# A mixture-of-experts round whose last two items share one phase: gates and ups of both, then downs of both

### What is the reference?

```python
def hier_moe(h, router_g, router_gb, router_e, router_eb, w_gate, w_up, w_down):
    ...                                   # top-1 group, top-2 experts in it: combine (tokens x 16)
    y = jnp.zeros((n_tok, d), jnp.float32)
    for e in range(N_EXPERTS):            # 16 experts, hidden width 512
        he = jax.nn.silu(t @ w_gate[e]) * (t @ w_up[e])
        y = y + combine[:, e:e + 1] * (he @ w_down[e]).astype(jnp.float32)
    return y.astype(h.dtype).reshape(bsz, seq, d)
```

### What was edited?

SyncE's loop over a round's later items takes four at a time, not two, and loads the last two as gate, up, gate, up, down, down. TensorE's item is cut into two functions, one for gates, ups and transposes and one for the downs; for the last two items (6 and 7) it calls the first function for both, then the second for both. The scatter of item 6 moves from the transposes of item 7 to between the two halves of item 7's downs. Item 7's heT gets a home of its own in xT, as item 6's is then still in use. ScalarE's and VectorE's parts on the down products are moved accordingly.

```diff
+        def heT_part(i, c, cols):
+            if i == PAIRS - 1:
+                return xT[:, c // 2, c % 2 * P + cols.start:c % 2 * P + cols.stop]
+            return heT[:, c, cols]
...
-                with sp.Fori(first + 4, last, 2) as g0:
+                with sp.Fori(first + 4, last, 4) as g0:
                     for o in range(2):
                         load_gate(g0 + o, o)
                         load_up(g0 + o)
                         load_down(g0 + o)
+                    for o in range(2):
+                        load_gate(g0 + 2 + o, o)
+                        load_up(g0 + 2 + o)
+                    for o in range(2):
+                        load_down(g0 + 2 + o)
...
                     act.wait_ge(he_turned.sem, he_turned.item(g0, i, 1))
+                    if i == PAIRS - 1:
+                        act.activation(xT[:, 0:2, 0:2 * P], psum[:, 0, :].rearrange("p (a n) -> p a n", a=2), ACT.Copy).then_inc(heT_ready.sem, 1)
+                        return
...
                         item(g0, i)
+                        if i < PAIRS - 2:
+                            round_sums(g0, i)
...
+                    for i in range(PAIRS - 2, PAIRS):
+                        round_sums(g0, i)
...
-                def item(g0, i):
+                def gate_up(g0, i):
...
-                    if i > 0:
+                    if 0 < i < PAIRS - 1:
                         scatter(g0, i - 1, (0,))
...
-                    if i > 0:
+                    if 0 < i < PAIRS - 1:
                         scatter(g0, i - 1, (1,))
...
                     pe.wait_ge(heT_ready.sem, heT_ready.item(g0, i, 1))
-                    for b in range(2):
+
+                def down(g0, i, parts=(0, 1)):
+
+                    for b in parts:
...
-                        item(g0, i)
+                        gate_up(g0, i)
+                        if i < PAIRS - 2:
+                            down(g0, i)
...
+                    down(g0, PAIRS - 2)
+                    down(g0, PAIRS - 1, (0,))
+                    scatter(g0, PAIRS - 2)
+                    down(g0, PAIRS - 1, (1,))
                     scatter_last(g0, PAIRS - 1)
...
-                    if i > 0:
+                    if 0 < i < PAIRS - 1:
                         add_items(g0, i - 1)
...
                         item(g0, i)
-                    add_items(g0, PAIRS - 1)
+                        if i < PAIRS - 2:
+                            split_sums(g0, i)
+                    for i in range(PAIRS - 2, PAIRS):
+                        split_sums(g0, i)
+                        add_items(g0, i)
```

More of the change, by code:

```diff
@@ L684, in item, with round_sums @@
                         copy_pick(g0, i + 1)
+                def round_sums(g0, i):
                     for n, summed_up in ((0, y_summed.item(g0, i, 1)), (1, downed.item(g0, i, 2))):
@@ L1090, in item @@
                                 for e in range(2):
-                                    ins = pe.matmul(psum[e * SLOTS:(e + 1) * SLOTS, 2 + n, :], heT[:, c, e * SLOTS:(e + 1) * SLOTS],
+                                    ins = pe.matmul(psum[e * SLOTS:(e + 1) * SLOTS, 2 + n, :], heT_part(i, c, slice(e * SLOTS, (e + 1) * SLOTS)),
                                                     down_w[:, e, c, n * COLS:(n + 1) * COLS], start=(c == 0), stop=(c == HC - 1))
@@ L1491, in item, with split_sums @@
                                             ALU.mult).then_inc(xT_ready_d.sem, 2 if q == 0 else 1)
+                def split_sums(g0, i):
                     for n in range(2):
```

### Where does the old version spend its time?

One profiled execution on the slowest core, in us unless ns is written; L12 is line 12 of the kernel. 1 busy time (PEld: TensorE's weight loads), 2 busy tenths in 40 slices (PEclk: granted clock), 3 DMA queues, 4 the chain that ended last, 5 costly groups with the idle time before them and its releaser, 6 DMA issues.

```text
span 714.6 us, 9124 instructions
## 1 busy us (share of the span) xinstructions
PE 670.8 (94%) x3452; PEld 384.6 (54%) x3452; DVE 308.9 (43%) x605; ACT 191.9 (27%) x342; POOL 16.3 (2%) x29
## 2 busy tenths in 40 slices
PE   6998999999999999998999989999999999999984
PEld 5877778733543543542388768785353453453431
DVE  3479886711331321321474798865131331231224
ACT  3438434311201201201154445442111111111102
POOL 3000000200000000000020000000000000000000
PEclk9999999999999999999999999999999999999998
DMA  9974039999999999999986330898999999999991
GB/s 334 341 276 168 1 137 389 372 421 404 422 406 394 422 421 421 421 421 421 402 285 223 130 118 30 328 389 338 424 403 423 403 423 415 421 422 419 421 414 63
DMA packets 46026, 240.95 MB, mean 337 GB/s; under 512 B 3457, under 2 KB 3649, under 8 KB 21281
## 3 DMA queue, kind: packets, MB, share of 16 engines
q1 hardware_dynamic: 44800, 238.21, 82.8%
q0 software_dynamic: 1040, 2.04, 1.1%
q10 hardware_dynamic: 144, 0.13, 0.1%
HBM read 239.32 MB, written 1.05 MB: 336 GB/s over the span
## 4 chain that ended last, share of the span: by engine, by line
PE 74%; DMA 10%; DVE 8%; ACT 4%; issue 2%; SPq 1%; DVEq 0%; PEldq 0%; ACTq 0%
PE psum L1059 28%; PE psum L746 14%; PE psum L1091 14%; DMA up_w<-in_w_up 7%; PE psum L1043 4%; DMA down_w<-in_w_in 3%; PE psum L1004 3%; PE psum L766 2%; ACT xT L671 1%; PE psum L973 1%; DVE scores L1200 1%; PE psum L1071 1%; PE psum L914 1%; PE psum L731 1%; DVE scores L1182 1%
## 5 line engine op out<-in xcount | busy, mean ns | idle before, releaser
L746 PE MATMUL psum<-piece_hi,hT_part 128*128 128x512 f32 x416 | 130.2, 394 | 3.4 <-ACT gate_b L611 1.5
L1059 PE MATMUL psum<-up_w,xT 128*64 128x512 f32 x512 | 113.3, 594 | 4.9 <-DMA up_w<-in_w_up 4.9
L1091 PE MATMUL psum<-down_w,scores 128*64 128x512 f32 x512 | 113.5, 595 | 0.6 <-ACT scores L680 0.6
L746 PEld LDWEIGHTS psum<-piece_hi,hT_part 128*128 128x128 f32 x416 | 76.7, 188 | 21.0 <-issue 5.8
L746 PE MATMUL psum<-piece_lo,hT_part 128*128 128x512 f32 x208 | 81.2, 391 | 0.0
L1059 PEld LDWEIGHTS psum<-up_w,xT 128*64 128x64 f32 x512 | 37.7, 137 | 76.7 <-issue 68.2
L1091 PEld LDWEIGHTS psum<-down_w,scores 128*64 128x64 f32 x512 | 36.6, 137 | 64.7 <-issue 63.1
L1495 DVE TENSOR_TENSOR y_lo<-psum,y_hi 128x512 fp32r<-128x512 f32 x32 | 22.1, 691 | 110.9 <-ACT y_hi L687 110.9
L1059 PE MATMUL psum<-gate_a,xT 128*64 128x512 f32 x256 | 56.6, 593 | 1.2 <-DMA gate_a<-in_w_gate 1.2
L1059 PE MATMUL psum<-gate_b,xT 128*64 128x512 f32 x256 | 56.4, 593 | 0.0
L1474 DVE SCALAR_TENSOR_TENSOR work<-work,psum 128x512 f32<-128x512 f32 x16 | 11.0, 687 | 100.8 <-ACT work L678 100.8
(11 more groups left out here) (234 smaller groups left out, 763.2 us busy)
## 6 DMA issues: line engine op xcount, KB each, us to landing
up_w<-in_w_up SPq DMA_DIRECT2D x32, 2048.0 KB, 13.7
down_w<-in_w_down SPq DMA_DIRECT2D x64, 1024.0 KB, 11.7
gate_b<-in_w_gate SPq DMA_DIRECT2D x32, 1024.0 KB, 13.0
gate_a<-in_w_gate SPq DMA_DIRECT2D x32, 1024.0 KB, 15.9
up_w<-in_w_in SPq DMA_DIRECT2D x6, 2048.0 KB, 13.4
down_w<-in_w_in SPq DMA_DIRECT2D x4, 2048.0 KB, 21.3
down_w<-in_w_out SPq DMA_DIRECT2D x4, 2048.0 KB, 7.8
up_w<-in_w_in SPq DMA_DIRECT2D x4, 1024.0 KB, 8.4
```

Of the source, the lines that this page charges most:

```text
L746: ins = pe.matmul(o, src[a][:, c, t * P:(t + 1) * P], w[b][:, c, :], start=(c == 0 and n == 0), stop=(c == DC - 1 and n == len(parts) - 1))
L1059: ins = pe.matmul(psum[e * SLOTS:(e + 1) * SLOTS, bank, :], xT[:, c, k:k + SLOTS], w[:, e, c, :], start=(c == 0), stop=(c == DC - 1))
L1091: ins = pe.matmul(psum[e * SLOTS:(e + 1) * SLOTS, 2 + n, :], heT[:, c, e * SLOTS:(e + 1) * SLOTS], down_w[:, e, c, n * COLS:(n + 1) * COLS ...
```

### What were the times without the change?

| what | value |
| --- | --- |
| time, median of 3 runs | 716.33 us |
| time of the profiled execution, its span | 716.53 us, 714.6 us |
| TensorE busy | 670.8 us (94%) |
| VectorE, ScalarE busy | 308.9 us (43%), 191.9 us (27%) |
| moved by DMA | 240.95 MB, mean 337 GB/s |
| gates and ups of one item on TensorE (chain) | 13.75 us |
| downs of one item on TensorE (chain) | 6.92 to 7.13 us |
| gated product he on VectorE (L1477) | 747 ns |
| four transposes of it (L1071) | 0.47 us |
| copy of heT on ScalarE (L680) | 597 ns |
| scatter of one item on TensorE (L1043), two halves | 1.13 + 1.18 us |

### What happened to the run time?

New time over old: 1.0173, so slower.

| | before | after |
| --- | --- | --- |
| time, median of 5 runs each | 716.33 us (715.28 to 720.13) | 728.94 us (728.34 to 731.7) |
| time of the profiled execution, its span | 716.53, 714.6 us | 728.34, 726.4 us |

The ratio is 1.0173, 95% interval 1.0138 to 1.0207: slower by 1.7%, some 12.6 us. The direction was forecast; the time lies above the range of 718 to 725.5.

The account below looks back on a forecast made before the run. The prediction took transfers, not TensorE, to bound the kernel late in a round. Losses of 3.3 us in the second layer and about 2.2 in the first gave 716.3 + 5.5 = 721.8 us, range 718 to 725.5.

Parts of the forecast that it names:

- The end is set by transfers, with nothing to win: Late in a round: transfers, not TensorE, bound the kernel; the new order can win almost nothing, any hole is paid in full.
- The hole: Before item 7's downs, second layer: queue dry near 686.6 us, load out at 688.0, first half lands at 695.8, not 693.3.
- The clock: First half of item 7's downs, after the wait: 3.6 us of products on TensorE, with no term for a lower clock.
- The scatter between the halves: Between the halves of item 7's downs: 2.3 us of scatter for item 6 that used to fill a wait, to 701.7.
- The second layer in sum: End of the second layer's round: TensorE ends at 705.3 us instead of 701.9, 3.3 us later.
- The first layer: End of the first layer's round: transfers trail by 1.8 us more, the hole is smaller and the loss about 2.2 us.
- Nothing downstream absorbs it: After the rounds' ends: no later work takes up the loss, so the whole 5.5 us reaches the kernel's time.

### Why the prediction had the right mechanism and a size less than half of the measured one

The main cause of the 12.6 us is that item 7's down weights had to wait for item 6's downs, which used the same buffer. This wait left a hole of 4.4 us in transfers that were otherwise full, made TensorE stand 4.09 us, and let its granted clock fall to half for the work that followed. With item 7's down weights loaded into another free buffer, and everything else as in the change, the kernel took 720.03 us, 1.0031 times the kernel before, where the change as it was took 728.94, 1.0173 times; on the chains 9.0 of the 13.0 us that the two rounds' ends had lost came back.

- **The end is set by transfers, with nothing to win.** Right. Before the change the last weights landed just as TensorE came to them: at 351.18 us in the first layer, where their products began at 351.22, and at 698.2 in the second, where they began at about 698.4. With the free buffer, and so without the hole, the kernel is still not faster; there it is the scatter between the halves of item 7's downs that keeps the end late, and no longer the last weights.
- **The hole.** The place was right, the size was not. The prediction had the queue run dry at 686.6 us, the load of item 7's first half go out at 688.0 and land at 695.8, 2.5 us later than before. In the second layer, less the 4.6 us by which the stretch began later, the queue ran dry when forecast (at 686.9, as the window from 690 to 692 moved 77% of its time), but the load went out at 690.3: 3.3 us after the queue ran dry, not 1.4. The step that failed was to let TensorE run through item 7's gates and ups without a wait, with 2.1 us for gating, transposes and copy. In the trace the second half of the ups waited for its weights (they ended 1.2 us later than forecast), the chain took 2.56 us (688.07 to 690.63), and the issue followed the products' end by 0.58 us. The load itself then took 7.00 us, not 7.8, which gave 0.8 back; it landed 1.5 us later than forecast.
- **The clock.** This term was missing altogether: the prediction gave the first half of item 7's downs 3.6 us after an idle stretch. They took 5.35 us in both layers, because the granted clock stood at 0.50 there: 1.7 us a round. With TensorE kept busy in the wait by extra products they took 3.65 us and the kernel 726.25 us.
- **The scatter between the halves.** Forecast 2.3 us, measured 2.8 (707.34 to 710.12): its second half reuses the two banks of the first and waits for VectorE's additions. With the scatter moved into the wait for item 7's weights, the kernel took 724.79 us; part of that gain is the clock's.
- **The second layer in sum.** 1.5 from the landing, 0.1 from landing to start, 1.75 from the clock and 0.5 from the scatter are 3.8 us and lead, with rounding, from the forecast 3.3 to the measured loss of 7.2 us.
- **The first layer.** Forecast 2.2, as transfers there trail TensorE by 1.8 us more, which was to make the hole smaller. It lost 5.8 us, and the step is wrong: the hole is 4.4 us in both layers. (In the first the windows of 2 us from 336 to 344 moved 258, 25, 82 and 389 GB/s.) Where TensorE waits for the last up weights, the hole depends on what follows their landing (products, chain, first half of the downs, issue) against what is still queued, and a longer trail moves both alike: in both layers the queue ran dry 7.2 us after that landing and the load went out 10.5 us after it. The first layer did lose 1.4 us less than the second (1.1 was forecast), for another reason: its round's end had been 2.0 us longer before, and most of that trail was gone after the change. The last up weights landed 38.6 and 36.7 us after item 6's gates began before the change, 28.7 and 28.2 us after it.
- **Nothing downstream absorbs it.** Right: the stretch between the two rounds' ends took 296.7 us, and the tail 12.67 us, before and after.

With the free buffer 4.0 us of the two rounds' loss remain. On the chains that is the scatter of 2.8 us between the halves in each layer, less an earlier start of item 7's downs in the first layer (2.3 us) and with a later one in the second (0.5 us). This was read from one trace; no run took the scatter out of that kernel.

### What carries over to other kernels?

When work is regrouped into phases, ask of each single buffer how much other traffic stands in the queue between its use and its reload; before, 8 MB of other weights covered the downs, after, nothing did. Price the hole from the landing that starts the chain, not from the engine's pace: here products, gating, transposes, copy, first half of the next products and issue came to 10.5 us from the last up weights' landing to the next load, while the queue ran dry 7.2 us after that landing. A long wait on TensorE can cost more than itself: add the work that then runs at half clock. Here waits of 4.09 and 4.07 us cost 1.7 us each on top; a wait of 2.43 us, in the variant with the scatter moved, did not. If a free buffer exists, a load that goes there may be issued long ahead: with item 7's down weights in the free gate buffer, the load of their first half was issued 26.76 us before it landed and cost TensorE 0.23 us of waiting in the second layer. The Trainium skill, on its page "DMA: Bandwidth & Descriptors", in "Rules for kernel authors", gives the rule to issue a DMA early, compute, and wait for it late; this trace agrees, with that wait.

### What did the runs show of the hardware that had not been expected?

After TensorE had stood for 4.09 us (4.07 in the first layer), its matmuls ran at 592 ns as long as the clock was at 1.00 and at up to 1061 ns where it was granted at 0.50, that is 1.2 in place of 2.4 GHz. The fall did not come with the first of them: in the second layer the windows show 1.00 from 702 to 703, 0.55 in the next microsecond and 0.50 until 706, although TensorE was busy all that time. The Trainium skill, on the page "TensorE: Matmul & The Clock Gate", in the part on the HAM clock gate, says that in the kernels measured there the gate passed either half the pulses or all of them, and nothing between. This trace agrees: the pairs of weight loads between these products begin 0.43 us apart at first and 0.85 us apart later, and the 0.55 and 0.74 fit windows that hold both rates.

A fall came after shorter waits too, but seldom: in the variant with the free buffer the clock fell to 0.50 in the second layer during item 6's downs (8.78 us), after waits of 1.08, 0.85 and 0.98 us with work between them. In the other seven rounds of the four kernels with the change these downs took 7.27 to 7.35 us, although some had waits as long: in the first layer of the change as it was after 1.29, 0.85 and 0.98 us, and with the scatter moved, in the second layer, after 1.10, 0.85 and 1.01 us. In that last kernel the clock fell later in the second layer, after waits of 0.90 and 1.09 us around part of the scatter, and not in the first, after 0.89 and 0.67 us. Before the change two waits of 0.98 and 1.29 us in the second layer left the clock at 1.00. What decides between these cases is not shown.

A 2 MB load, issued as two transfers to a queue that had run dry, landed 7.0 us after its second issue in both layers, where 2 MB take 5.0 us at the 421 GB/s of a full queue. In the second layer 2.46 MB had moved by that landing, 0.36 MB of them for the next half; by an estimate at 421 GB/s that is 0.9 of the 2 us, and the other 1.1 us no other load covers.
